# A hybrid attention and recurrence block on eight cores: modulation loads moved behind the top-key rounds, recurrence levels interleaved with other work

### What does this kernel compute?

```python
mod = silu(c) @ w_ada + b_ada                    # six parts: shift1, scale1, gate1, shift2, scale2, gate2
h = rms_norm(x, norm1_g) * (1 + scale1) + shift1
q_lat, a_k, a_v, k_idx, w_idx, b_q, b_f, b_i, b_g, gate_a, gate_b = split(h @ w_in)
# attention: an indexer scores the keys, each query keeps its top 128 of 512
out_a = dsa_attention(a_q, a_k, a_v, q_idx, k_idx, w_idx)
# recurrence (HGRN2), query silu(b_q): S_t = diag(f_t) S_{t-1} + (1 - f_t) outer i_t,  o_t = S_t^T q_t
out_b = rms_norm(hgrn2(silu(b_q), b_f, b_i)) * silu(b_g)
merged = sigmoid(gate_a) * (out_a @ w_proj_a) + sigmoid(gate_b) * (out_b @ w_proj_b)
x = x + gate1 * (merged @ w_out)
h2 = rms_norm(x, norm2_g) * (1 + scale2) + shift2
x = x + gate2 * (square(relu(h2 @ w_mlp1 + b_mlp1)) @ w_mlp2 + b_mlp2)
```

### Which lines change?

Three things are changed together. (1) The order of the loads: modulation units 20 to 23 stood ahead of pe 1 to pe 3; now 20 comes behind pe 9, 21 behind pe 11, 22 behind pe 13 and 23 behind pe 15, and the four slots that open last go to pe 10, pe 11, ada 21 and pe 12. (2) VectorE does ada 20 after the rounds, 21 and 22 within levels 4 and 5, and 23 after the softmax; the scaled keys go one each into levels 0 to 3. (3) TensorE does the `bqg` product right behind the second projection, the query's transposes early (into bank 6), and between the levels the key spreads, the states in two halves and two gate products; the other gate products move behind the recurrence's output, and the logits behind the levels. The total of the loads and products is the same.

```diff
--- before.py
+++ after.py
@@ -65,11 +65,14 @@
 N_PE = E_MLP + N_UP + N_DOWN
 ORDER += [("p2", 0), ("ada", 8), ("p2", 1), ("ada", 9), ("ada", 10), ("p2", 2), ("ada", 11), ("pe", 0), ("ada", 12), ("p2", 3),
           ("ada", 13), ("p2", 4), ("ada", 14), ("ada", 15), ("ada", 16), ("p2", 5)]
-ORDER += [("ada", _k) for _k in range(17, 22)]
-ORDER += [("pe", 1), ("ada", 22), ("pe", 2), ("ada", 23)] + [("pe", _n) for _n in range(3, N_PE)]
+ORDER += [("ada", _k) for _k in range(17, 20)]
+
+ADA_BEHIND = {9: 20, 11: 21, 13: 22, 15: 23}
+for _n in range(1, N_PE):
+    ORDER += [("pe", _n)] + ([("ada", ADA_BEHIND[_n])] if _n in ADA_BEHIND else [])
 AT = {u: n for n, u in enumerate(ORDER)}
 
-ADDED = {("ada", 11): "x", ("pe", 0): "x", ("pe", 9): "splits", ("pe", 10): "splits", ("pe", 11): "splits", ("pe", 12): "splits"}
+ADDED = {("ada", 11): "x", ("pe", 0): "x", ("pe", 10): "splits", ("pe", 11): "splits", ("ada", 21): "splits", ("pe", 12): "splits"}
 
 
 def ring_plan():
@@ -392,17 +395,15 @@
                 act.wait_ge(i_done, t + 1)
                 a(i_nat[:, t], bank[t][:], ACT.Identity, scale=valid[:, t:t + 1]).then_inc(i_taken, 1)
 
+            act.wait_ge(pe_used, E_GATE - 1)
+            a(bsig[:], bank[0][:], ACT.Sigmoid).then_inc(bsig_ready, 1)
             for t, b in enumerate((1, 2, 3, 7)):
                 act.wait_ge(kd_turned, t + 1)
                 a(kd_nat[:, t], bank[b][:], ACT.Copy).then_inc(kd_taken, 1)
-            act.wait_ge(pe_used, E_GATE - 1)
-            a(bsig[:], bank[0][:], ACT.Sigmoid).then_inc(bsig_ready, 1)
+            act.wait_ge(hq_turned, 1)
+            a(hg_kq[:, 1], bank[6][:, 0:BH * OWN], ACT.Copy).then_inc(hq_ready, 1)
             act.wait_ge(state_done, 1)
             a(state[:], bank[5][:], ACT.Copy).then_inc(state_ready, 1)
-            act.wait_ge(hq_turned, 1)
-            a(hg_kq[:, 1], bank[4][:, 0:BH * OWN], ACT.Copy).then_inc(hq_ready, 1)
-            act.wait_ge(pe_used, E_GATE + 3)
-            a(sig[:, 0], bank[3][:], ACT.Sigmoid).then_inc(gate_ready, 1)
 
             act.wait_ge(o_done, 1)
             a(o_sq[OWN:P], bank[0][OWN:P, :], ACT.Square).then_inc(osq_ready, 1)
@@ -422,6 +423,8 @@
                 a(prT[:, j].rearrange("p b t -> p (b t)"), bank[4 + j % 2][:], ACT.Copy).then_inc(probT_ready, 1)
             act.wait_ge(pv_done, 1)
             a(oaT[:].rearrange("p j t -> p (j t)"), bank[0][:, 0:PAIRS * OWN], ACT.Copy).then_inc(oa_ready, 1)
+            act.wait_ge(pe_used, E_GATE + 3)
+            a(sig[:, 0], bank[3][:], ACT.Sigmoid).then_inc(gate_ready, 1)
             act.wait_ge(pe_used, E_GATE + 7)
             a(sig[:, 1], bank[7][:], ACT.Sigmoid).then_inc(gate_ready, 1)
             act.wait_ge(merged, 1)
@@ -580,19 +583,17 @@
                 step(v.match_replace(score[:], top8[:], score[:], TAKEN))
                 if i == 2:
                     split_low_p2(11)
-                if i % 2 and i < 14:
+                if i % 2 and i < 6:
                     ada(17 + i // 2)
 
-            step(v.tensor_scalar(score[:], score[:], TAKEN_BELOW, -FORBID, ALU.is_gt, ALU.mult))
-            step(v.tensor_tensor(score[:], score[:], mask, ALU.add))
-            for j in range(PAIRS):
-                dve.wait_ge(k_spread, j + 1)
-                v.tensor_tensor(kT[:, j], kT[:, j], bank[(4, 5, 7, 4)[j]][:], ALU.mult).then_inc(k_ready, 1)
             dve.wait_ge(bsig_ready, 1)
             v.tensor_tensor(bsilu[:], bank[0][:], bsig[:], ALU.mult).then_inc(bsilu_ready, 1)
             dve.wait_ge(late_zero, 1)
             v.tensor_scalar(heads_of(hg_kq[:, 0]), own_f, -1.0, 1.0, ALU.mult, ALU.add)
             step(v.tensor_copy(heads_of(hg_ef[:, 1]), own_f))
+            step(v.tensor_scalar(score[:], score[:], TAKEN_BELOW, -FORBID, ALU.is_gt, ALU.mult))
+            step(v.tensor_tensor(score[:], score[:], mask, ALU.add))
+            ada(20)
 
             dve.wait_ge(hq_ready, 1)
             dve.wait_ge(lvl_made, 1)
@@ -612,6 +613,11 @@
                 v.tensor_tensor(hg_qk[:, l % 2].rearrange("p (b two h) -> p b two h", two=2, h=H), halves(hg_kq, H),
                                 halves(hg_ef, H), ALU.mult).then_inc(lvl_ready, 1)
                 step(v.tensor_tensor(halves(hg_ef, H), halves(hg_ef, H), other_ends(hg_ef, H), ALU.mult))
+                if l < PAIRS:
+                    dve.wait_ge(k_spread, l + 1)
+                    v.tensor_tensor(kT[:, l], kT[:, l], bank[(4, 5, 7, 4)[l]][:], ALU.mult).then_inc(k_ready, 1)
+                else:
+                    ada(17 + l)
                 taken(l - 1)
             dve.wait_ge(lvl_done, 1)
             v.tensor_tensor(hg_kq[:, 1], hg_kq[:, 1], hg_ef[:, 1], ALU.mult).then_inc(qpre_ready, 1)
@@ -633,6 +639,7 @@
                 dve.wait_ge(exp_done, j + 1)
                 step(v.reciprocal(P_SUM[:, j:j + 1], P_SUM[:, j:j + 1]))
                 v.tensor_scalar(pr[:, j], pr[:, j], P_SUM[:, j:j + 1], None, ALU.mult).then_inc(prob_ready, 1)
+            ada(23)
             dve.wait_ge(ada_used, 5 * KC)
             v.scalar_tensor_tensor(out=A2, in0=SCALE2, scalar=1.0, in1=col[:, V_G2:V_G2 + KC], op0=ALU.add, op1=ALU.mult)
 
@@ -838,6 +845,10 @@
             half_unit(10)
             half_unit(11, done=i_done)
 
+            own = lambda t, k: (t[:, k],) * 2
+            pe.wait_ge(i_taken, 1)
+            for n in range(N_BQG):
+                last = unit_products(E_BQG + n, bank[0], [own(h_own, 2 * n + i) for i in range(2)], n == 0, n == N_BQG - 1)
             pe.wait_ge(kd_ready, BH)
             for t, b in enumerate((1, 2, 3, 7)):
                 if t < 3:
@@ -845,56 +856,60 @@
                 for h in range(BH):
                     last = nc.tensor.transpose(bank[b][:, h * P:(h + 1) * P], kd[:, h, t * P:(t + 1) * P], ident)
                 last.then_inc(kd_turned, 1)
-            own = lambda t, k: (t[:, k],) * 2
-            for n in range(N_BQG):
-                last = unit_products(E_BQG + n, bank[0], [own(h_own, 2 * n + i) for i in range(2)], n == 0, n == N_BQG - 1)
-
-            pe.wait_ge(kd_taken, TB)
-            pe.wait_ge(k_inverse, 1)
-            pe.wait_ge(qbd_ready, 4)
-            for j, b in enumerate((4, 5, 7, 4)):
-                if j == 3:
-                    pe.wait_ge(k_ready, 1)
+
+            def spread(j):
+
                 for t in range(TB):
                     for e in range(2):
                         g = AH * t + 2 * j + e
-                        last = mm(bank[b][tile[e], t * P:(t + 1) * P], K_RS[:, g:g + 1].to_broadcast([P, HD]), ident, True, True)
+                        last = mm(bank[(4, 5, 7, 4)[j]][tile[e], t * P:(t + 1) * P], K_RS[:, g:g + 1].to_broadcast([P, HD]), ident,
+                                  True, True)
                 last.then_inc(k_spread, 1)
-            pe.wait_ge(k_ready, 3)
-            for h in range(BH):
-                for t in range(TB):
-                    last = mm(bank[5][:, h * P:(h + 1) * P], kd_nat[:, t, h * P:(h + 1) * P], i_nat[:, t, h * P:(h + 1) * P],
-                              t == 0, t == TB - 1)
-            last.then_inc(state_done, 1)
+
+            def states(heads):
+
+                for h in heads:
+                    for t in range(TB):
+                        last = mm(bank[5][:, h * P:(h + 1) * P], kd_nat[:, t, h * P:(h + 1) * P], i_nat[:, t, h * P:(h + 1) * P],
+                                  t == 0, t == TB - 1)
+                return last
 
             def gates(n):
                 b, q = divmod(n, 4)
                 unit_products(E_GATE + n, bank[3 + 4 * b], [own(h_own, 2 * q + i) for i in range(2)], q == 0, q == 3)
 
-            gates(0)
-            pe.wait_ge(k_ready, PAIRS)
+            def logits(j):
+
+                mm(bank[(4, 5, 6, 1)[j]][:], qbd[:, j], kT[:, j], True, True).then_inc(logit_done, 1)
+
+            pe.wait_ge(k_inverse, 1)
+            pe.wait_ge(qbd_ready, 4)
+            spread(0)
             pe.wait_ge(bsilu_ready, 1)
+            pe.wait_ge(score_taken, 1)
             for h in range(BH):
-                last = nc.tensor.transpose(bank[4][:, h * OWN:(h + 1) * OWN], bsilu[0:OWN, h * P:(h + 1) * P], ident[0:OWN, 0:OWN])
+                last = nc.tensor.transpose(bank[6][:, h * OWN:(h + 1) * OWN], bsilu[0:OWN, h * P:(h + 1) * P], ident[0:OWN, 0:OWN])
             last.then_inc(hq_turned, 1)
-            def logits(j):
-
-                mm(bank[(4, 5, 6, 1)[j]][:], qbd[:, j], kT[:, j], True, True).then_inc(logit_done, 1)
-
+            spread(1)
+            pe.wait_ge(kd_taken, TB)
 
             for l in range(-1, LEVELS):
-                if l in (-1, 1, 3):
-                    gates((l + 3) // 2)
                 if l < 0:
                     pe.wait_ge(hq_ready, 1)
                     pe.wait_ge(lvl_ready, 1)
+                elif l == 0:
+                    spread(2)
+                elif l == 1:
+                    pe.wait_ge(k_ready, 1)
+                    spread(3)
+                elif l == 2:
```

(40 more changed lines are left out.)

### Where does the old version spend its time?

How to read it: one execution, slowest core, us unless ns; L and a number is a source line. 1 busy time by engine, 2 the same in 40 slices (tenths; PEclk the granted TensorE clock), 3 DMA queues, 4 the chain that set the end, 5 groups by cost and what they waited for, 6 DMA issues and landing times.

```text
span 301.1 us, 3552 instructions; the slowest of 8 cores (296.3 to 301.1 us)
## 1 busy us (share of the span) xinstructions
PE 250.8 (83%) x1438; PEld 153.6 (51%) x1438; DVE 168.4 (56%) x313; ACT 77.5 (26%) x136; POOL 1.7 (1%) x10
## 2 busy tenths in 40 slices
PE   4319978699999999999942998899956979798974
PEld 1217756578788877888432746354331323232320
DVE  1868999866972999999998257601023010201012
ACT  5431342456146523203200000860030000000100
POOL 1000000000000000000000000000000000000000
PEclk9999999999979999999995799999985999999999
DMA  7999999999999999989599999999999999999971
GB/s 132 276 330 314 329 323 331 332 333 320 329 340 335 338 348 332 315 280 330 197 272 315 338 328 348 336 330 343 345 332 335 340 335 323 343 330 344 340 282 39
DMA packets 13698, 93.80 MB, mean 312 GB/s; under 512 B 1521, under 2 KB 1905, under 8 KB 3186
## 3 DMA queue, kind: packets, MB, share of 16 engines
q1 hardware_dynamic: 13682, 93.58, 94.6%
HBM read 93.31 MB, written 0.26 MB: 311 GB/s over the span
## 4 chain that ended last, share of the span: by engine, by line
PE 44%; DVE 28%; DMA 21%; ACT 2%; issue 2%; SPq 2%; DVEq 0%
PE bank L689 43%; DMA ring<-in_units 21%; DVE ring L463 10%; DVE score L580 4%; DVE top L579 4%; DVE w_lo L496 2%; DVE decay L561 1%; DVE kd L563 1%; SPq L262 1%; SPq L252 1%; PE bank L929 1%; DVE h_lo L517 1%; DVE uT L668 0%; DVE u_in L666 0%; DVE kd L557 0%
## 5 line engine op out<-in xcount | busy, mean ns | idle before, releaser
L463 DVE CUSTOM_DVE_ANT_0 ring<-ring,c_act,col 128x1024 f32<-128x1024 f32 x48 | 59.5, 1279 | 2.9 <-DMA ring<-in_units 2.6
L689 PE MATMUL bank<-h_hi,w_hi 128*128 128x512 f32 x72 | 31.0, 431 | 11.3 <-DVE h_lo L517 11.3
L689 PE MATMUL bank<-ring,h 128*64 128x512 f32 x128 | 30.8, 640 | 3.2 <-DVE h L659 3.2
L666 DVE TENSOR_TENSOR u_in<-bank,col 128x512 f32<-128x512 f32 x4 | 2.8, 692 | 54.3 <-PE bank L971 54.3
L689 PE MATMUL bank<-ring,uT 128*64 128x512 f32 x128 | 28.6, 596 | 5.0 <-DVE uT L668 4.5
L689 PE MATMUL bank<-h_lo,w_hi 128*128 128x512 f32 x72 | 29.7, 412 | 0.0
L689 PE MATMUL bank<-h_hi,w_lo 128*128 128x512 f32 x72 | 29.6, 411 | 0.0
L689 PE MATMUL bank<-ring,h_own 128*64 128x512 f32 (+2 forms) x160 | 26.7, 455 | 0.0
L496 DVE TENSOR_TENSOR w_lo<-ring,w_hi 128x1024 fp32r<-128x1024 f32 (+1 forms) x20 | 21.1, 1057 | 8.5 <-ACT w_hi L309 7.4
L689 PE MATMUL bank<-w_hi,h_hi 128*128 128x512 f32 x64 | 25.8, 403 | 0.0
L689 PE MATMUL bank<-w_hi,h_lo 128*128 128x512 f32 x64 | 25.0, 390 | 0.0
(11 more groups left out here) (205 smaller groups left out, 305.2 us busy)
## 6 DMA issues: line engine op xcount, KB each, us to landing
ring<-in_units SPq DMA_DIRECT2D x82, 1024.0 KB, 18.5
ring<-in_units SPq DMA_DIRECT2D x4, 900.0 KB, 19.8
xT<-in_xt SPq DMA_DIRECT2D x4, 512.0 KB, 8.0
ring<-in_units SPq DMA_DIRECT2D x1, 768.0 KB, 14.9
con<-in_const SPq DMA_DIRECT2D x1, 610.0 KB, 16.8
out<-y SPq DMA_DIRECT2D x2, 128.0 KB, 1.7
col<-in_cols SPq DMA_DIRECT2D x1, 124.5 KB, 2.9
c_row<-in_c SPq DMA_DIRECT2D x1, 4.0 KB
```

What stands on the lines that cost most here:

```text
L463: v.tensor_tensor_reduce(out=w, in0=w, in1=c_act[:], scale=1.0, scalar=col[:, V_BADA + f:V_BADA + f + 1], op0=ALU.mult, op1=ALU.add, accum ...
L689: return nc.tensor.matmul(out_, lhsT, rhs, start=start, stop=stop, skip_group_check=True)
```

### What were the times without the change?

| what | value |
|---|---|
| runs | 300.74 us median of 3 (300.37 to 324.13) |
| the profiled execution | 302.89 us, span of its slowest core 301.1 us, other cores 296.3 to 300.6 us |
| busy share PE, DVE, ACT | 83%, 56%, 26% |
| DMA | 93.80 MB, mean 312 GB/s; queue q1 takes 94.6% of 16 engines' span |
| ring loads, median from issue to landing | 18.5 us |
| last ring load | issued at 266.81 us, landed 28.38 us later, then PE 1.96 us |
| DVE's top-key rounds | first MAX at 119.52 us, last MATCH_REPLACE from 161.12 us |
| PE waits for DVE's scaled keys (L590) | 10.1 us, once, until 163.75 us |

### What happened to the run time?

The kernel now needs 1.7% more time.

The changed kernel took 307.88 us (median of 6, 303.41 to 324.93) against 300.94 us (median of 6, 300.19 to 329.72) of the kernel before; the ratio is 1.0169, interval [1.0116, 1.0222]. The forecast was 301.0 us and no change. The ratios and intervals leave out executions that were over 1.5% above the fastest of their kernel, or in which one half of the cores ended over 1% behind the other at a lower clock.

What follows compares the result with a forecast made beforehand. The prediction took the load stream to bound the kernel: -3.5 us from the first gap and +3.8 us from a new dry spell gave about +0.3 us, so 301.0 us and no change, range 297.0 to 304.5.

Steps and rivals of the forecast that it cites:

- Saves 3.5 us in the first gap: Load stream at 140 to 150 us: four added slots near 142, four more by 149, recover about 3.5 of 4 us lost.
- The dry spell costs 2.5 to 5 us: Load stream near 175 to 178 us: unit pe 13 and followers wait for the gates, the stream runs dry, costing 2.5 to 5 us.
- The times of the gate products: TensorE: first two gate products at levels 4 and 5, near 167 to 170 us; third behind the recurrence's output, near 178 to 180.
- the eight queued units: Load stream: eight units queued from 142 to 149 us have landed near 171, with only two more released by the dry spell.
- The sum: Whole kernel: -3.5 us in the first gap and +3.8 us for the dry spell, so about +0.3 us.
- The states at the full clock: TensorE's states: 5.40 us at the low clock, about half at the full one; decides between low and high dry-spell cost.
- TensorE's lead is given to waiting: Attention part: TensorE's lead of some 8 us goes to waiting for units, since 36 units at 3.27 us stand behind.
- The end is set by the load stream: End of the kernel: the last unit lands near 295.2 us; VectorE or TensorE work removed counts only through ring slots.

### Why was the prediction wrong?

The forecast was no change, 301.0 us, from a stream of weight loads that gains 3.5 us in one place and loses 2.5 to 5 us in another. The changed kernel took 307.88 us against 300.94. Two things made it slower.

The main cause of the loss that every chip shows: the load stream runs dry behind the top-key rounds, since the loads now wait for merge-gate products that TensorE does too late. Over the eight cores the DMA engines stood idle for 6.7 us in 160:200, against 0.1 us before. With the first two gate products put ahead of the recurrence's levels, the next two into levels 4 and 5, and nothing else altered, the idle time fell to 0.1 us and the kernel took 0.9898 [0.9842, 0.9953] of the time before, where the changed kernel took 1.0119 [1.0034, 1.0204] on the same chip; on the slowest core the last unit landed 7.3 us earlier and the span was 7.3 us shorter.

The larger part of the 7 us between the two medians is another thing: in five of the six executions a pair of neighbouring cores (a low pair) ran at a mean granted clock near 0.90 or below. The one without took 303.41 us, 2.5 us above the kernel before; the other 4.5 us come with the low pair, and why it came so often is open.

- **How the order makes the hole.** The third gate product ends at about the same time in both kernels, near 179 us. Before, it was load 55 (counted from zero) that waited for the slot that this product frees; in the new order it is load 51. The four modulation units that used to stand ahead, and were used within the rounds, were the ones that gave slots there. Four units at an estimated 3.2 us (1.049 MB at 330 GB/s) are 13 us less of stock in the queue, and the earlier end of the rounds does not bring the third product forward. With the new load order alone, in the old program of TensorE, a hole was there too (6.2 us idle, ratio 1.0044 [1.0011, 1.0076]), though a later one, which waits for the fifth product.

- **"Saves 3.5 us in the first gap" missed.** The idle time in 130:160 went from 3.2 to 1.9 us, so 1.3 us came back. As a mean of the eight cores, the share of 145:150 did rise, from 0.56 to 1.01. But the four added slots open only at the end of the second projection, as before: the share of 140:145 went from 0.79 to 0.75, and that of 135:140 fell from 1.00 to 0.88. Nearly the whole low stretch had been booked as recovered.

- **"The dry spell costs 2.5 to 5 us" missed.** It measured 6.6 us of idle time. The times of the gate products were forecast well (167 to 170 and 178 to 180; measured ends 168.6, 170.7 and 178.8). What failed was the stock: the eight queued units were placed near 171, when on core 6 they were in by about 169, before the first new load could start. (The first load that waits for a gate product is modulation unit 23, not pe 13, whose slot comes from the `bqg` product.) So there were two holes, a 2 us step at share 0.07 and then 4 us at 0.19 and 0.00, and behind each release the engines started only about 2 us later. The sum was -3.5 + 3.8; in idle time it was -1.3 + 6.6.

- **The states at the full clock.** They were to take about half of 5.40 us; they took 4.1 us in two halves. The gate products came on time all the same, so the sum does not hang on it.

- **"TensorE's lead is given to waiting" held.** TensorE starts the MLP at 217.2 to 219.6 us instead of 225.5 to 228.3, and core 0 then waits 7.7 us for units. With TensorE held in front of the output projections, so that the MLP started 5 to 15 us later than in the changed kernel, the ratio was 1.0132, against 1.0119 without: the lead buys next to nothing.

- **"The end is set by the load stream" was only partly true of the kernel before.** On five of its cores the last unit's landing closes the chain, on the other three TensorE does, without any wait for a unit in the MLP. The two limits were in near balance.

- **Idle time and span do not move one for one.** In the first pair of traces 5.3 us more of idle DMA in 130:200 go with a mean span that is 1.6 us longer, the two low cores included. The same 93.80 MB kept the engines busy for 284.7 us before and 280.0 us after (share times length, mean of the eight cores). The Trainium skill, HBM Reference, "Specifications (TRN2)", says that the two cores of a domain share its bandwidth, by which one core's hole could speed its neighbour. The runs give no sign of it: on another chip the busy time was 284.3 us with the holes and 283.4 us with the holes closed. Why the first trace's loads ran faster stays open.

- **What the prediction did not have at all: a third level of the clock.** In the profiled execution cores 6 and 7 ran the MLP at a granted clock of 0.81, between the two levels of 1.2 and 2.4 GHz, from about 223 us to the end, but for stretches of some 3 us at 0.50 (two on core 6), when cores 4 and 5 had 1.00. There TensorE was the last to end, at 305.8 us, with its loads in by 295. The Trainium skill, TensorE: Matmul & The Clock Gate, "Seeing it yourself", has a peak-current limit at 13/16 (81.2%) that takes a whole die; the level agrees, the extent does not, since here only two cores of the die fell.

What stays open: whether the change brings the low pair more often, for instance by closing TensorE's pause of 10 us before the scaled keys. The counts lean that way. Where the clocks are on record, the two kernels with TensorE's old program had a low pair in 8 of 36 executions (the kernel before 6 of 26, the new load order alone 2 of 10), and the changed kernel in 10 of 16. With the pause filled by idle products in the kernel before it was 4 of 5, and with the gate products put earlier 8 of 11. No run isolates the cause. It matters: with the gate products earlier, an execution without a low pair took 299.51 to 301.50 us and one with it 309.35 to 314.65, so against the 302.06 us and more of the kernel before on that chip there is a gain only in the former. Nor was it tried whether the old load order with TensorE's new program has a hole.

### What carries over to other kernels?

In a ring of load slots, moving a load behind others does not only move its landing: every later load then waits for another consumer. List for each load whose use frees its slot, with the time of that use, and compare the stock (units free to go, times the pace) with the longest pause between uses. Here the units queued by 147 us were in by 169, the next two by 177.5, and the product that freed the slot behind them ended at 178.8. When such work units exist that need nothing but a landed tile, as the gate products, put them where the stream needs a slot, not where the engine has a gap, and count how often the denser program runs at a lower clock.

### What did the runs show of the hardware?

The granted clock can stand at 0.81 for two neighbouring cores at once, here from about 223 us to the end but for stretches of some 3 us at 0.50, with the rest of the die at 1.00; the MLP's first products went from a median of 592 to 698 ns. A hole in the load stream lasts longer than the wait that made it: the third gate product ended near 178.8 us, and the share was 0.00 in 179:181.
